# Expert weights in transfers of 2 MB for teams of four experts with 32 slots each, and x loaded in pieces and transposed before the gain, in a hybrid attention, retention and mixture-of-experts layer

**Profiler page.** One profiled execution on the slowest core, in us unless ns is written; L12 is line 12 of the kernel. 1 busy time (PEld: TensorE's weight loads), 2 busy tenths in 40 slices (PEclk: granted clock), 3 DMA queues, 4 the chain that ended last, 5 costly groups with the idle time before them and its releaser, 6 DMA issues.

```text
span 1456.8 us, 17365 instructions
## 1 busy us (share of the span) xinstructions
PE 1381.3 (95%) x6665; PEld 777.1 (53%) x6665; DVE 494.2 (34%) x671; ACT 324.6 (22%) x513; POOL 61.0 (4%) x47
## 2 busy tenths in 40 slices
PE   4999999999998799999999999999999999999996
PEld 3888888888887443443434434334344343443432
DVE  5455977544754231131211311213113121131113
ACT  4445554555543010110101101011010010110100
POOL 1000035500100000000000000000000000000000
PEclk9999999999999899999999999999999999999999
DMA  7553544444655599999999999999999999999993
GB/s 271 191 176 132 186 160 142 158 162 148 231 173 214 213 405 422 421 423 422 421 422 422 422 422 422 422 422 422 422 422 422 423 422 422 421 423 422 422 422 161
DMA packets 94965, 482.51 MB, mean 331 GB/s; under 512 B 7609, under 2 KB 36289, under 8 KB 45265
## 3 DMA queue, kind: packets, MB, share of 16 engines
q1 hardware_dynamic: 94176, 478.84, 82.2%
q0 software_dynamic: 752, 3.18, 0.7%
HBM read 479.89 MB, written 2.10 MB: 331 GB/s over the span
## 4 chain that ended last, share of the span: by engine, by line
PE 80%; DMA 14%; DVE 3%; ACT 2%; issue 1%; SPq 0%; ACTq 0%; DVEq 0%; POOLq 0%
PE ps L1348 24%; DMA ring<-w_dram 13%; PE ps L1382 9%; PE ps L1110 9%; PE ps L1112 8%; PE ps L1111 8%; PE ps L1331 8%; PE ps L1311 8%; DVE w_lo L682 1%; ACT flat L630 1%; PE ps L1126 1%; DMA flat<-norm_g_dram 1%; ACT flat L618 1%; PE ps L1398 1%; DVE buf_a L665 0%
## 5 line engine op out<-in xcount | busy, mean ns | idle before, releaser
L1348 PE MATMUL ps<-ring,flat 128*64 128x512 f32 x2048 | 448.6, 593 | 23.0 <-DMA ring<-w_dram 22.0
L1348 PEld LDWEIGHTS ps<-ring,flat 128*64 128x64 f32 x2048 | 150.9, 137 | 315.5 <-issue 315.5
L1043 DVE TENSOR_TENSOR xs<-xs,ps 128x512 f32<-128x512 f32 x136 | 93.4, 687 | 486.9 <-PE ps L1331 465.0
L682 DVE TENSOR_TENSOR w_lo<-ring,w_hi 128x964 fp32r<-128x964 f32 (+2 forms) x144 | 180.7, 1276 | 148.1 <-ACT w_hi L428 147.5
L1110 PE MATMUL ps<-w_hi,zT_hi 128*128 128x482 f32 (+2 forms) x576 | 224.7, 390 | 5.3 <-DVE w_lo L682 5.3
L1382 PE MATMUL ps<-ring,flat 128*64 128x512 f32 x1024 | 224.0, 595 | 1.0 <-ACT flat L630 0.2
L1111 PE MATMUL ps<-w_lo,zT_hi 128*128 128x482 f32 (+2 forms) x576 | 222.1, 386 | 0.0
L1112 PE MATMUL ps<-w_hi,zT_lo 128*128 128x482 f32 (+2 forms) x576 | 222.0, 385 | 0.0
L428 ACT CAST w_hi<-ring 128x964 fp32r<-128x964 f32 (+2 forms) x144 | 142.8, 1015 | 116.4 <-PE ps L1112 116.2
L1382 PEld LDWEIGHTS ps<-ring,flat 128*64 128x64 f32 x1024 | 72.1, 137 | 142.8 <-issue 137.8
L626 ACT ACTIVATE flat<-ps 128x512 f32<-128x512 f32 x16 | 9.6, 597 | 558.8 <-PE ps L1348 558.8
(11 more groups left out here) (183 smaller groups left out, 518.5 us busy)
## 6 DMA issues: line engine op xcount, KB each, us to landing
ring<-w_dram SPq DMA_DIRECT2D x384, 1024.0 KB, 15.1
ring<-w_in_dram SPq DMA_DIRECT2D x52, 964.0 KB, 4.8
ring<-w_out_dram SPq DMA_DIRECT2D x16, 1024.0 KB, 5.0
ring<-w_in_dram SPq DMA_DIRECT2D x4, 940.0 KB, 4.8
xs<-x_dram SPq DMA_DIRECT2D x2, 1024.0 KB, 7.0
flat<-norm_g_dram POOLq DMA_DIRECT2D x2, 1024.0 KB, 8.2
out_dram<-xs SPq DMA_DIRECT2D x4, 512.0 KB, 2.6
const<-consts_dram POOLq DMA_DIRECT2D x1, 576.0 KB, 10.9
```

The source lines that it names most:

```text
L682: V.tensor_tensor(split(w_lo, u), raw(u), split(w_hi, u).bitcast(F32), ALU.subtract).then_inc(lo_done, 1)
L1043: V.tensor_tensor(xo, xo, ps[:, 3 - s % 2, :], ALU.add).then_inc(added, 1)
L1348: last = mm(ps[half, m // 2, :], h_e[:, c, half], w[m][:, cc * NB:(cc + 1) * NB], start=(c == 0), stop=(c == C - 1))
```

**Timings so far.**

- time, median of 3 runs: 1459.16 us (1456.6 to 1461.06)
- the profiled execution's own time: 1458.88 us
- its span: 1456.8 us
- TensorE busy, matmul / weight load: 1381.3 us (95%) / 777.1 us (53%)
- VectorE / ScalarE busy: 494.2 us (34%) / 324.6 us (22%)
- HBM read / written: 479.89 MB / 2.10 MB
- chain that ended last: PE 80%, DMA 14%, DVE 3%, ACT 2%

**Task.**

```python
for l in range(DEPTH):
    h = rms_norm(x, norm1_g[l])
    proj = h @ w_in[l]
...
    mixed = jnp.concatenate([attn_out.astype(x.dtype), ret_out], axis=-1) @ w_out[l]
    x = x + mixed

    x = x + hier_moe(rms_norm(x, norm2_g[l]), w_group[l], w_router[l], w1[l], w3[l], w2[l])
...
def hier_moe(h, w_group, w_router, w1, w3, w2):
...
    a = jnp.einsum('nd,edf->nef', hf, w1)
    b = jnp.einsum('nd,edf->nef', hf, w3)
    y = jnp.einsum('nef,efd->nd', jax.nn.silu(a) * b * comb[..., None].astype(h.dtype), w2)
```

**Modification.** The first projection's input is now made from x itself: x is loaded in four pieces of 512 columns (the first ahead of the first weights, the rest ahead of the second transfer of weights), TensorE transposes it as it is, and the gain, itself turned into a column by a transpose, is applied as the copy out of PSUM is rounded. The sums of squares come behind the first units, and the row order of w_in goes from p-major to c-major. The expert loop goes over 8 teams of four experts with 32 slots each, in place of 16 pairs with 64. A team has 48 chunks of 1 MB; a transfer carries the same chunk of two neighbouring experts, 2 MB, and has one of six semaphores. Of a team's chunks w1 of all four experts comes first in each quarter, then w3, and the slots are released four at a time.

```diff
@@ -52,8 +52,9 @@
 BW = 2 * -(-IN_WIDTH // (2 * BLOCKS))
-SLOTS = 64
-PAIRS = EXPERTS // 2
+SLOTS = 32
+TEAM = P // SLOTS
+TEAMS = EXPERTS // TEAM
 PASSES = SEQ // SLOTS
...
@@ -67,9 +68,13 @@
 SPLIT = 4
+X_PARTS = 4
+X_COLS = D // X_PARTS
 RING = 12
-PAIR_CHUNKS = 24
+SPAN = 2
+UP_CHUNKS, DOWN_CHUNKS = 8 * TEAM, 4 * TEAM
+TEAM_CHUNKS = UP_CHUNKS + DOWN_CHUNKS
...
@@ -88,6 +93,11 @@
     return 16 * (k // RING + 1)
+
+
+def transfer(k):
+
+    return chunk_slot(k) // SPAN
...
@@ -294,11 +306,18 @@
         def _(sp):
-            sp.dma_start(xs[:, 0, :], x_v[0]).then_inc(x_in[0], 16)
-            sp.dma_start(xs[:, 1, :], x_v[1]).then_inc(x_in[1], 16)
-
+            def load_x(i):
+                cols = slice(i * X_COLS, (i + 1) * X_COLS)
+                sp.dma_start(xs[:, :, cols], x_t[:, :, cols]).then_inc(x_in[i], 16)
+
+            load_x(0)
+            sp.dma_start(ident, consts[:, IDENT:IDENT + P]).then_inc(ident_in, 16)
+            sp.dma_start(g_rows[:, :], norm1_g.rearrange("l (c p) -> (l c) p", p=P)).then_inc(g1_in, 16)
             for q in range(UNITS // 2):
+                if q == 1:
+                    for i in range(1, X_PARTS):
+                        load_x(i)
                 if q >= RAW:
...
@@ -312,21 +331,23 @@
             def load(k, src):
-                sp.dma_start(ring[:, chunk_slot(k), :], src.rearrange("o p n -> (o p) n")).then_inc(landed[chunk_slot(k)], 16)
+                sp.dma_start(ring[:, chunk_slot(k):chunk_slot(k) + SPAN, :],
+                             src.rearrange("o p n -> p o n")).then_inc(landed[transfer(k)], 16)
-                if k < 16:
-                    q, m = k // 4, k % 4
-                    return (w1_v if m < 2 else w3_v)[bass.ds(number * 2 + m % 2, 1), q]
-                q, m = (k - 16) // 2, k % 2
-                return w2_v[bass.ds(number * 2 + m, 1), :, q * 2048:(q + 1) * 2048]
-
-            def pair(it, number):
-
-                for k in range(PAIR_CHUNKS):
-                    sp.wait_ge(ring_used, it * PAIR_CHUNKS + (k - RING + 1))
+                experts = bass.ds(number * TEAM + k % TEAM, SPAN)
+                if k < UP_CHUNKS:
+                    q, up = k // (2 * TEAM), k // TEAM % 2
+                    return (w3_v if up else w1_v)[experts, q]
+                q = (k - UP_CHUNKS) // TEAM
+                return w2_v[experts, :, q * 2048:(q + 1) * 2048]
+
+            def team(it, number):
+
+                for k in range(0, TEAM_CHUNKS, SPAN):
+                    sp.wait_ge(ring_used, it * TEAM_CHUNKS + (k - RING + SPAN))
                     load(k, chunk(k, number))
...
@@ -336,37 +357,36 @@
-            for k in range(RING):
+            for k in range(0, RING, SPAN):
                 if k < RAW:
-                    sp.wait_ge(lo_done, UNITS - 2 * (RAW - 1 - k))
+                    sp.wait_ge(lo_done, UNITS - 2 * (RAW - SPAN - k))
                 elif k == RAW:
                 load(k, chunk(k, 0))
-            for k in range(RING, PAIR_CHUNKS):
-                sp.wait_ge(ring_used, k - RING + 1)
+            for k in range(RING, TEAM_CHUNKS, SPAN):
+                sp.wait_ge(ring_used, k - RING + SPAN)
                 load(k, chunk(k, 0))
-            with sp.Fori(1, PAIRS) as it:
-                pair(it, it)
+            with sp.Fori(1, TEAMS) as it:
+                team(it, it)
             sp.wait_ge(flag_ready, 1)
                 with sp.Fori(1, PASSES) as pass_:
-                    with sp.Fori(0, PAIRS) as number:
-                        pair(pass_ * PAIRS + number, number)
-                store(8 * (PASSES * PAIRS + 1))
+                    with sp.Fori(0, TEAMS) as number:
+                        team(pass_ * TEAMS + number, number)
+                store(8 * (PASSES * TEAMS + 1))
             with sp.Else():
-                store(8 * (PAIRS + 1))
+                store(8 * (TEAMS + 1))
             sp.wait_ge(stored, 16 * 4)
         def _(pool):
-            pool.dma_start(g_row, norm1_g.partition_broadcast(P).rearrange("p l n -> p (l n)")).then_inc(g1_in, 16)
-            pool.dma_start(const[:, :], consts).then_inc(const_in, 16)
             pool.wait_ge(z_turned, 8)
             pool.dma_start(gr_rows[:, :], ret_norm_g.rearrange("l (h d) -> (l h) d", d=HD)).then_inc(ret_gain_in, 16)
+            pool.dma_start(const[:, P:CONSTS], consts[:, P:CONSTS]).then_inc(const_in, 16)
             pool.wait_ge(gains_in, 64)
...
@@ -411,15 +431,20 @@
             act.wait_ge(eps_set, 1)
-            for th in range(TH):
-                act.wait_ge(x_in[th], 16)
+            nc.scalar.activation(st[:, RSTD:RSTD + 1], st[:, EPS_AT:EPS_AT + 1], ACT.Sqrt).then_inc(warmed, 1)
+            act.wait_ge(g_turned, 1)
+            nc.scalar.copy(g_col[:, :], ps[:, 7, 0:C]).then_inc(g_ready, 1)
+            act.wait_ge(g_ready, 1)
+
+            def round_z(k):
+                act.wait_ge(z_turned, k + 1)
+                for c in (2 * k, 2 * k + 1):
+                    nc.scalar.activation(zT_hi[:, c * 256:(c + 1) * 256], ps[:, k, c % 2 * 256:(c % 2 + 1) * 256],
+                                         ACT.Copy, scale=g_col[:, c:c + 1]).then_inc(zT_hi_done, 1)
+
+            def square_x(th):
                 nc.scalar.activation(buf_b[:, th * D:(th + 1) * D], xs[:, th, :], ACT.Square,
                                      accum_out=st[:, SSQ + th:SSQ + th + 1]).then_inc(ssq_done, 1)
-            act.wait_ge(ssq_done, TH)
-            norm_root(st[:, RSTD:RSTD + TH], st[:, SSQ:SSQ + TH], D, root_done)
-            for k in range(8):
-                act.wait_ge(z_turned, k + 1)
-                nc.scalar.copy(zT_hi[:, k * 512:(k + 1) * 512], ps[:, k, :]).then_inc(zT_hi_done, 1)
...
@@ -505,9 +530,20 @@
-            act.wait_ge(rstd_ready, 1)
             for u in range(UNITS):
+                if u < 8:
+                    round_z(u)
                 round_unit(u)
+                if u in (5, 6):
+                    for i in range(X_PARTS):
+                        act.wait_ge(x_in[i], 16)
+                    square_x(u - 5)
+                if u == 7:
+                    act.wait_ge(ssq_done, TH)
+                    act.wait_ge(warmed, 1)
+                    norm_root(st[:, RSTD:RSTD + TH], st[:, SSQ:SSQ + TH], D, root_done)
+                if u == 11:
+                    act.wait_ge(rstd_ready, 1)
                 if u % BLOCK_UNITS == 3 and BLOCK_UNITS < u < UNITS_IN + BLOCK_UNITS:
...
@@ -666,16 +702,14 @@
-            v.wait_ge(g1_in, 16)
-            for th in range(TH):
-                v.wait_ge(x_in[th], 16)
-                gained(g_row, th, 0, P)
-            v.wait_ge(root_done, 1)
-            V.reciprocal(st[:, RSTD:RSTD + TH], st[:, RSTD:RSTD + TH]).then_inc(rstd_ready, 1)
-            for k in range(8):
-                v.wait_ge(zT_hi_done, k + 1)
-                V.tensor_tensor(zT_lo[:, k * 512:(k + 1) * 512], ps[:, k, :],
-                                zT_hi[:, k * 512:(k + 1) * 512].bitcast(F32), ALU.subtract).then_inc(zT_lo_done, 1)
+            v.wait_ge(g_ready, 1)
+
+            def rest_z(k):
+                v.wait_ge(zT_hi_done, 2 * k + 2)
+                for c in (2 * k, 2 * k + 1):
+                    V.scalar_tensor_tensor(zT_lo[:, c * 256:(c + 1) * 256], ps[:, k, c % 2 * 256:(c % 2 + 1) * 256],
+                                           g_col[:, c:c + 1], zT_hi[:, c * 256:(c + 1) * 256].bitcast(F32),
+                                           ALU.mult, ALU.subtract).then_inc(zT_lo_done, 1)
...
@@ -860,7 +894,12 @@
             for u in range(UNITS):
+                if u < 8:
+                    rest_z(u)
                 rest_unit(u)
+                if u == 8:
+                    v.wait_ge(root_done, 1)
+                    V.reciprocal(st[:, RSTD:RSTD + TH], st[:, RSTD:RSTD + TH]).then_inc(rstd_ready, 1)
                 if u in (110, 111):
...
@@ -1042,38 +1081,42 @@
-            with v.Fori(0, PAIRS - 1) as it:
-                pair(it)
-            pair(PAIRS - 1, more=False)
+            with v.Fori(0, TEAMS - 1) as it:
+                team(it)
+            team(TEAMS - 1, more=False)
             v.wait_ge(flag_ready, 1)
             with v.If(over > 0):
-                pick_tokens(PAIRS)
-                with v.Fori(PAIRS, PASSES * PAIRS - 1) as it:
-                    pair(it)
-                pair(PASSES * PAIRS - 1, more=False)
-                add_scattered(PASSES * PAIRS)
+                pick_tokens(TEAMS)
+                with v.Fori(TEAMS, PASSES * TEAMS - 1) as it:
+                    team(it)
+                team(PASSES * TEAMS - 1, more=False)
+                add_scattered(PASSES * TEAMS)
             with v.Else():
-                add_scattered(PAIRS)
+                add_scattered(TEAMS)
-            def turn_z():
-
-                for k in range(8):
-                    for cc in range(2):
-                        for th in range(TH):
-                            c = 2 * k + cc
```

(137 more changed lines are left out.)

**Forecast.** The prediction took the DMA queue, at 422 GB/s in the expert stage, as the bound. Minus 14 at the start, 3 at the ring restart and 7 at the end gave 1435 us; slightly faster transfers made it 1433, range 1421 to 1446.

**Effect.** Change in run time: -1.4%.

| | before | after |
|---|---|---|
| time, median | 1459.13 us (1456.60 to 1461.06, 4 executions) | 1438.01 us (1437.26 to 1438.52, 4 executions) |
| ratio | | 0.9856, 95% interval 0.9839 to 0.9873 |
| profiled span | 1456.8 us | 1435.1 us |
| TensorE busy, matmul | 1381.3 us (95%) | 1060.0 us (74%) |
| chain that ended last | PE 80%, DMA 14% | DMA 50%, PE 43% |

A forecast was written before the change was run, and what follows sets the result against it.

The forecast's parts named there:

- The loop is bound by the queue: Expert stage: the DMA queue sets the pace at 422 GB/s, 924 us for about 372 chunks after the ring refills.
- The halving itself: Expert stage: four products of 32 rows instead of two of 64 should halve TensorE's time on weights, which only makes it wait.
- The start: Before the first product: transposes need only a quarter of x, no gain broadcast or VectorE pass precedes them; minus 14 us.
- The restart of the ring: First up products: slots are first released after half of a 7.1 us quarter, so expert reads restart earlier; minus 3 us.
- The end: Behind the last expert byte: only 3.7 us of down products instead of 14.8; minus 10 us, of which 7 kept.
- The deduction for the clock: Last pieces at the end: a waiting TensorE may get a lower clock, so 7 of the 10 us are kept.
- The rate: Expert reads: fewer, larger transfers may lift 422 GB/s slightly, moving the forecast from 1435 to 1433 us.

**Why the prediction was right, and where a step missed.**

**The main cause.** The kernel became 21 us faster because the path became shorter at three edges around a stream of expert weights that kept its rate. By the profiles: 12.1 us at the start (first up product at 482.1 us instead of 494.2), 3.0 us between the first up product and the last weights (935.1 us to 932.1), mainly where the full ring of weight slots begins to move again, 6.6 us behind the last weights (27.5 us to 20.9). Done alone, the new start took 1446.17 us and the new expert loop 1447.08, beside 1458.26 before: 12.1 and 11.2 us. That is 23.3 in sum, 2.2 more than both together, of which 1.7 are a scatter that ran at a lower clock in the changed kernel's trace.

**The forecast** was 1433 us with a range of 1421 to 1446; 1438.0 was measured.

**The loop is bound by the queue: right.** The prediction said that halving TensorE's work on the weights only makes it wait. From 640 to 1000 us TensorE fell from 348 to 229 us busy and the queue stayed at 422 GB/s. With the gather products done twice, 52 us more work, the loop was as long (932.4 us beside 932.1) and the waits for weights shrank by 43 us. With the new start alone, TensorE still 348 of 360 us busy, the 12 us came through in full. There is one small exception, which the prediction didn't have: the pairs let the rate drop once soon after the restart, to 357 GB/s from 520 to 530 us before the change and to 353 from 510 to 520 with the new start alone. With the teams it stays at 421 or more in those stretches, which is worth 1.5 us. Whether the lighter TensorE work or the new order of releases removes the drop was not tried.

**The halving itself: right at the full clock.** Before, 32 instructions of up products with 64 output rows took 7.09 us; now 32 with 32 output rows, again over all 128 rows of weights and 512 columns each, take 3.67 us, and the number of instructions for all experts is the same. That is 115 ns for one beside 222, a factor of 1.93. Over the whole stage the factor is smaller, since the mean granted clock fell too: TensorE is busy 329.6 us with the up products instead of 448.6, and 144.5 us with the down products instead of 224.0. The waits hide that. The Trainium skill, page TensorEngine Tiling (Array Packing), section Theoretical Speedup, gives up to 2x for a dimension of at most 64 and up to 4x for one of at most 32; the trace agrees with the ratio of the two as a bound.

**The start: the gain was sized 14 us, it was 12.1, and a step of it failed.** The prediction held that the transposes need only a quarter of x, so that TensorE would run as if from 12 to 14 us. But all eight groups of transposes are issued ahead of the first product, and in order, so that the product stands behind the last piece of x, and the last three pieces are queued behind the first weights. The chain shows it: TensorE does the two groups of the first piece, waits until 11.2 us for the second, then does the other six in 5.0 us, with the first product at 16.0 us. With x in one transfer ahead of everything the first product came at 15.1 us. Nor is the missing broadcast of the gain a gain in itself: before, the chain stood behind it until 10.7 us, and now it stands behind x until 11.2. The first product comes 11.4 us earlier because VectorE's pass over x (7.2 us) is gone, because the rounding of x and of the first weights (3.3 us between the last transpose and the first product before) runs beside the transposes, and because some 1 us of transposes is done during the wait. The rest of the 12.1 us is two terms that the prediction didn't name. The projection gained 2.0 us more, mainly by the clock: before, its first products took 0.40 us each, at a granted clock of 0.55 from 27 to 29 us and 0.50 from 29 to 30, and now they take 0.22 at 1.00, so that its last product starts at 449.5 us instead of 462.9. From there to the first up product it lost 1.3 us (32.6 instead of 31.3). That the sum came out near 14 is in part luck.

**The restart of the ring: 3 us forecast, about 3.3 measured.** The first slots come free after 3.67 us of up products instead of 7. The bytes that had come by 505 us before the change, and by 489 us after it, put the restart of the reads (at a steady 422 GB/s) 8.8 us after the first up product before and 5.5 us after. The 3.0 us between the two marks are a net figure: 3.3 from the restart, 1.5 from the drop in rate that is gone, and some 1.7 lost at the end, where the last bytes come at 188 and 66 GB/s in the microseconds from 1412 and 1413 and TensorE's wait ends at 1414.2. That the forecast equals the stretch to a tenth is luck.

**The end: 10 us, of which 7 were kept; 6.6 measured.** The last quarter of the down products was to take 3.7 us at the full clock. It took 5.37, and the scatter 9.41 instead of 7.71, because the granted clock was lower: 1.00 in the microsecond from 1414, where the down products begin, 0.58 in the next and 0.50 from 1416 to 1418, and again 0.50 from 1422 to 1424, where the scatter begins. TensorE had waited from 1410 to 1414 us. Together that is 3.4 us of the 10. The deduction for the clock was of the right kind, and a little short in this execution. In another profiled execution of the same kernel the down products again took 5.37 us but the scatter 7.71, so that 1.7 us were lost.

**The rate: 2 us were granted to larger transfers, and there were none.** With 1 MB transfers in the otherwise changed kernel the rate was 422 GB/s too, and executions at equal levels differ by 0.2 and 0.7 us. The Trainium skill, page DMA: Bandwidth & Descriptors, section Bandwidth, has a table with 341 GB/s at 1 MB and 425 at 16 MB, for transfers that GpSimd issued; here SyncE issues them, they follow each other in a full queue, and 1 MB ones moved 422. The measurement decides: in a full queue the step from 1 MB to 2 MB gave nothing.

**The remaining difference** of 5 us between forecast and median is 1.9 of the start, 2 of the rate, and 0.4 of the end; the remaining 0.7 is within the spread of the executions.

**What to carry to other kernels.**

Where a queue at its full rate sets a stage, look first at its edges: what starts it, what lets a full ring move again, and how much work stands behind the last byte; the 12.1 us of the start, done alone, reached the end here one to one. When a load is cut into pieces, follow the order in which the consumer issues its instructions: TensorE took all four pieces here before its first useful product, and that came 0.9 us later than with one transfer. When a pass is taken off the start, look also at what stood between it and the first product: reordered rounding was worth 3.3 us here. An engine relieved by a third in such a stage may be granted a lower clock, so price the pieces that follow the last byte at that clock. And 32 slots hold only 32 tokens of an expert: on this input one pass was enough (192 transfers of 2 MB), but an expert with 33 to 64 tokens would send the changed kernel over all experts a second time and not the kernel before, which no run here shows.

**What the runs showed of the hardware that was not expected.**

The granted clock of TensorE in the expert stage fell from a mean of 1.00 to 0.82. With the new start alone, where TensorE hardly waits, it stayed at 1.00; with the new expert loop alone it was 0.82, and with the gather products done twice 0.85. Single stretches stand at 0.50, which is 1.2 GHz beside 2.4. TensorE now works in bursts: from 640 to 720 us its groups of 32 products take 3.6 to 6.2 us each, and before most of them it waits 1.6 to 6.3 us for weights. The Trainium skill, page TensorE: Matmul & The Clock Gate, section HAM oscillation, describes a kernel whose bursts are shorter than the wait for the next weights and each start at the lower clock. The trace agrees that the clock falls where waits for weights break up the work. It differs in the rest: most groups are as long as the wait before them or longer, some run at the full clock throughout (3.67 us for 32 products), and the last down products start at 1.00 and run at 0.50 from 1416 to 1418 us. The lower clock cost nothing that the end sees inside the stage, and 3.4 us behind it in the first trace.

The same program takes 1432.5 us or about 1437.8 us (nine executions of the changed kernel: two and seven), and the kernel with 1 MB transfers has the same two levels. In the two traces of the changed kernel, both of the upper level, the routing and first gather are longer: from the last product of the projection, which starts at 449.5 us in one, to the first up product it takes 32.6 us (32.7 in the other), where the trace of a lower execution with 1 MB transfers has 29.9 (449.2 to 479.1), and those with x in one transfer and with the gather doubled have 29.7. At the lower level the first up product thus comes some 15 us earlier than before the change (479.1 us beside 494.2), not 12. The clock falls there before the last logits in one (mean 0.80 from 449 to 455 us, the four transposes 1.11 us) and behind them in the other (1.00, 0.67 us), though TensorE had waited for the same VectorE work of 3.3 us right before the transposes in both. The gather of 64 products is 9.94 us beside 9.11. Another 1.4 to 1.7 us lie at the end in one trace (scatter 9.41 us beside 7.71) and at the start in another (last product of the projection 1.4 us later). What decides on which side of the fall the work lands was not tried. The kernel before is not of one time either: its 26 executions lie at 1456.4 to 1457.3, 1458.3 to 1459.2 and 1460.7 to 1461.3 us. Comparisons below 5 us on this kernel need the executions one by one, not the median alone.
